# Scores of each attention group issued inside the preceding weight tile, first block

**Profile.** The page is one execution under the profiler, slowest core; times in us unless marked ns, Lnnn a source line. Parts: engine busy times, 40 slices in busy tenths (PEclk is TensorE's granted clock), DMA queues, the critical chain, the costliest instruction groups (busy, mean ns, idle before and its releaser), DMA issues.

```text
span 3383.2 us, 36703 instructions
## 1 busy us (share of the span) xinstructions
PE 3082.9 (91%) x14580; PEld 2318.7 (69%) x14580; DVE 1385.6 (41%) x2593; ACT 981.9 (29%) x1626; POOL 283.8 (8%) x499
## 2 busy tenths in 40 slices
PE   4859998878999889999999997899999999999997
PEld 4757455545748668888888785677777765555686
DVE  3276622223132344545555424314544542333533
ACT  5212001113222253332222225324444441111321
POOL 3213400123000000000000000000000000000000
PEclk8979998879999989999999998899999999999899
DMA  6334521223333344445555423232222222121333
GB/s 150 93 94 135 102 72 49 73 63 89 105 127 98 107 130 151 135 133 174 183 180 175 172 94 105 69 92 79 70 69 72 69 58 61 56 58 55 110 96 106
DMA packets 439331, 347.42 MB, mean 103 GB/s; under 512 B 71872, under 2 KB 389504, under 8 KB 434944
## 3 DMA queue, kind: packets, MB, share of 16 engines
q1 hardware_dynamic: 406688, 242.12, 25.3%
q0 software_dynamic: 32480, 103.00, 10.1%
HBM read 321.99 MB, written 22.02 MB: 102 GB/s over the span
## 4 chain that ended last, share of the span: by engine, by line
PE 87%; DVE 6%; ACT 4%; issue 2%; DMA 1%; POOL 0%; DVEq 0%; SPq 0%; ACTq 0%; POOLq 0%
PE bank L3042 52%; PE bank L3077 15%; PE bank L3052 5%; PE bank L1962 1%; PE bank L2013 1%; PE bank L1989 1%; PE bank L2073 1%; PE bank L2034 1%; ACT work L3108 1%; ACT X L3121 1%; PE bank L591 1%; PE bank L534 1%; PE bank L1931 1%; PE bank L555 0%; PE bank L532 0%
## 5 line engine op out<-in xcount | busy, mean ns | idle before, releaser
L3175 DVE TENSOR_TENSOR ring_parts<-ring,ring_hi 128x1024 fp32r<-128x1024 f32 (+1 forms) x344 | 414.0, 1215 | 792.8 <-ACT ring_hi L3131 789.7
L3131 ACT ACTIVATE ring_hi<-ring 128x1024 fp32r<-128x1024 f32 (+1 forms) x344 | 358.5, 1054 | 639.2 <-DMA ring<-in_w_in 334.7
L3042 PE MATMUL bank<-A_parts,ring_hi 128*128 128x512 f32 x1072 | 438.9, 409 | 23.4 <-DVE ring_parts L3175 13.5
L3042 PE MATMUL bank<-B_parts,ring_hi 128*128 128x512 f32 (+1 forms) x1112 | 439.0, 395 | 4.5 <-DVE X_parts L3163 4.5
L3042 PE MATMUL bank<-A,ring 128*128 128x512 f32 x960 | 432.4, 609 | 4.6 <-DVE A L2315 4.6
L3042 PE MATMUL bank<-X_parts,ring_hi 128*128 128x512 f32 x1040 | 407.6, 392 | 0.0
L3042 PE MATMUL bank<-A_parts,ring_parts 128*128 128x512 f32 (+1 forms) x944 | 371.6, 394 | 0.0
L3042 PEld LDWEIGHTS bank<-A,ring 128*128 128x128 f32 x960 | 187.4, 197 | 233.7 <-issue 227.9
L3077 PE MATMUL bank<-ring_hi,A_parts 128*128 128x512 f32 x768 | 301.0, 392 | 8.7 <-DVE B_parts L3182 8.7
L3042 PE MATMUL bank<-B_parts,ring_parts 128*128 128x512 f32 (+1 forms) x784 | 306.0, 390 | 0.0
L3077 PE MATMUL bank<-ring_hi,B_parts 128*128 128x512 f32 x768 | 300.9, 392 | 1.8 <-DVE A_parts L3182 1.8
(11 more groups left out here) (476 smaller groups left out, 3851.2 us busy)
## 6 DMA issues: line engine op xcount, KB each, us to landing
ring<-in_w_in SPq DMA_DIRECT2D x288, 512.0 KB, 3.7
ring<-in_w_out SPq DMA_DIRECT2D x96, 512.0 KB, 3.7
work<-in_w_ada POOLq DMA_DIRECT2D x96, 512.0 KB, 4.8
ring<-in_w_in SPq DMA_DIRECT2D x48, 256.0 KB, 3.6
ring<-in_w_mem_kv SPq DMA_DIRECT2D x16, 512.0 KB, 4.1
x_keep<-X POOLq DMA_DIRECT2D x8, 1024.0 KB, 4.8
X<-x_keep POOLq DMA_DIRECT2D x8, 1024.0 KB, 8.7
X<-in_x SPq DMA_DIRECT2D x4, 1024.0 KB, 14.5
```

The lines of the kernel that those rows point to most:

```text
L3042: mm = nc.tensor.matmul(K.ps(st)[0:w, 0:t["n"]], lhsT=wp[:, j, :], rhs=columns(ap, kk), start=first, stop=end)
L3131: nc.scalar.activation(slot_view[key](ring_hi), slot_view[key](ring), ACT.Copy).then_inc(s_hi, 1)
L3175: nc.vector.tensor_tensor(slot_view[key](ring_lo), slot_view[key](ring), slot_view[key](ring_hi), ALU.subtract).then_inc(s_lo, 1)
```

**Old kernel.**

| | before |
|---|---|
| device time, median of 3 | 3380.38 us (3377.84 to 3382.25) |
| profiled execution | 3384.99 us |
| span in the trace | 3383.2 us |
| PE busy | 3082.9 us, 91% |
| PE weight load busy | 2318.7 us, 69% |
| DVE busy | 1385.6 us, 41% |
| ACT busy | 981.9 us, 29% |
| granted PE clock, mean | 0.943 |
| chain that ended last | PE 87%, DVE 6%, ACT 4%, issue 2%, DMA 1% |

**Reference program.**

```python
# diff_attention, one block of 128 queries, two score maps c = 0, 1 per head
s = jnp.einsum('bqhcd,bkhcd->bhcqk', qi, k).astype(jnp.float32) * scale
s = jnp.where(mask, s, MASK_VALUE)
p = jax.nn.softmax(s, axis=-1)
w = p[:, :, 0] - lam * p[:, :, 1]
return jnp.einsum('bhqk,bkhd->bqhd', w.astype(v.dtype), v)
...
o = rmsnorm(o, subln_g) * (1.0 - lambda_init)
# memory_attention
s = jnp.einsum('bqhd,bmhd->bhqm', q, mk).astype(jnp.float32) * (XATTN_HEAD_DIM ** -0.5)
p = jax.nn.softmax(s, axis=-1).astype(mv.dtype)
o = jnp.einsum('bhqm,bmhd->bqhd', p, mv)
```

**Change tried.** The first `at_s` of each group is taken out of the group and entered in `K.mids` for the tile ahead of it; every other step keeps its place. It concerns eleven tiles: q, k and v of heads 1 to 3, and the first two query tiles of the memory attention.

```diff
-    def attention_steps(n):
+    def attention_steps(n, scores=True):
         out = []
-        if n < len(units):
+        if scores and n < len(units):
             out.append(("at_s", n))
...
             if t_[0] == "tile":
-                while n < 4 * h + 4 * (i + 1) // len(tiles_):
+                upto, early = 4 * h + 4 * (i + 1) // len(tiles_), n
+                K.mids[t_] = [("at_s", n)]
+                while n < upto:
                     if n >= first and (n - first) % every == 0:
                         script.append(p2.pop(0))
-                    script += attention_steps(n)
+                    script += attention_steps(n, n > early)
                     n += 1
...
-    for st in script:
+    for st in script + [m for ms in K.mids.values() for m in ms]:
         kind = st[0]
```

**After the run.** The edit saved 1.1% of the run time.

| | before | after |
|---|---|---|
| device time, median of 4 each | 3380.07 us | 3341.72 us (3341.08 to 3343.45) |
| ratio, 95% interval | | 0.9887 (0.987 to 0.9905) |
| span in the trace | 3383.2 us | 3339.3 us |
| PE busy | 3082.9 us | 3064.9 us, 92% |
| DVE busy | 1385.6 us | 1385.3 us |

The change saves 38.4 us, 1.1%. The number of instructions is the same, 36703, and still PE's busy time is 18 us lower: a sign that something beside the waits has changed.

A forecast was written before the change was run, and what follows sets the result against it. The prediction took TensorE to set the end in the first block's attention stage, idling because of VectorE's order. Waits of 24.8 us plus 5 us of clock less 2 us of switches, some 28 us, gave 3352 us, range 3343 to 3364.

The forecast's parts named there:

- Waits removed: First block's attention: ten of eleven moved score steps lose the wait ahead of the transposes, 24.8 us in sum.
- the waits of such second units: Second unit of a pair in a group: its wait stays, 3.17 us each time.
- the waits grow with the row: Transposes opening a group: waits grow with the row, 2.53 us, and 2.22 and 2.67 us for the other two kinds.
- Middle of the tile long enough: Half a tile, about 7 us of TensorE work, exceeds the 2.5 us VectorE and ScalarE need, so transposes find operands ready.
- the slower outcome that I named: Middle scores wait inside the tile for rotary step or bank, clock falling in each tile, about 3390 us; slower 0.02.
- Switching out of and into a tile: Moved scores interrupt a tile's accumulation: 2 us charged for eleven switches.
- Clock given back: Tiles after waiting groups: the granted clock gives something back, 5 us over all groups, by estimate.

**Why the prediction was right in direction and too small in size.**

**The main cause.** In the kernel before, VectorE reduced the scores of attention unit n ahead of combining the softmax weights of unit n-1, and TensorE's transposes of unit n-1 waited for that combination. (A unit is one head and 128 queries; a group is what TensorE does between two weight tiles.) TensorE thus idled 2.1 to 2.7 us at the start of ten groups. With the scores half a tile earlier these ten waits are gone, and with them part of the time that TensorE ran at half clock. That VectorE's order was the cause, not the place of the scores, is shown both ways: swapping just those two steps in VectorE's queue, with the scores left behind the tile, gave 3343.2 us; moving the scores but holding VectorE back until the work ahead of the group was done gave 3382.0 us. The kernel before takes 3380.1 us, the changed one 3341.7 us.

**Waits removed: right for the ten, one more missed.** I summed ten waits to 24.8 us, and in the trace of the kernel before they are 24.8 us. Measured were 26.4 us (waits on the combination 43.6 us before, 17.2 us after). The other 1.6 us are the wait behind the scores of unit 15, the second of its group. I had taken the waits of such second units to be 3.17 us each and to stay; of the five, three are that long, one is 2.23 us, and that of unit 15 was 4.72 us before and 3.16 us after. I had also said that the waits grow with the row. They depend on the row of the scores and on that of the combination: 2.22 us for rows of 256 and 128, 2.53 us for 128 and 512, 2.67 us for 384 and 256. ScalarE was why the wait of unit 15 was longer than its like. In its timeline of the kernel before, the copy of a query tile, which may not overwrite queries still in use, stood ahead of unit 14's exponentials until the scores of unit 15 had been computed:

```profile
736.59 0.60 ACT L650 ACTIVATE work<-bank 128x512 f32<-128x512 f32 x1 [29.74 <-PE bank L555]
737.20 1.28 ACT L719 ACT_TABLE_LOAD   x1
738.50 0.61 ACT L719 ACTIVATE work<-work,par 128x384 f32<-128x384 f32 x1
...
739.11 0.60 ACT L719 ACTIVATE work<-work,par 128x384 f32<-128x384 f32 x1
```

After the change those exponentials are ahead of the copy in ScalarE's queue and begin at 683.73 us, inside the tile. With only VectorE's order swapped the copy still stood ahead of them, and the wait stayed at 4.72 us. The load of the function table takes 1.28 us; the Trainium skill ("ScalarE: Activation LUTs", What ACT_TABLE_LOAD costs) gives about 1283 ns for it, and the trace agrees. The same section adds a drain of about 1380 ns for every switch; in the lines above none shows, as the copy ends at 737.19 us, the load begins at 737.20 us and the exponential at 738.50 us.

**Middle of the tile long enough: right.** The combination of unit 4 ended at 543.9 us, 4.7 us ahead of its use. No score step inside a tile waited for the rotary step or for a bank, so the slower outcome that I named did not come about.

**Switching out of and into a tile: charged too high.** I charged 2 us for eleven switches. A tile of key columns and its scores took 14.57 us with the scores in the middle (534.05 to 548.62) and, with VectorE's order swapped instead, 14.47 us with the scores behind it (532.12 to 546.59), both at full clock. That is 0.1 us each, some 1.1 us for eleven.

**Clock given back: the step that failed.** I put it at 5 us. In the stage TensorE's busy time fell by 15.7 us at the same work, and that is net of the switches, so the clock gave back about 17 us in the profiles: half-clock time went from 99.0 to 51.2 us, the granted clock from 0.84 to 0.91. The medians differ by 38.4 us, which beside the 26.4 us of waits leaves 12 us, net of the switches too. I had put clock less switches at 3 us. That half clock came from the idling is shown by the run that left every order as it was and only put matmuls of constants into the ten waits. The transposes still came 3.59 us behind the scores (3.58 us before), and yet it took 3366.9 us, 13.6 us less than the 3380.5 us beside it, with 51.2 us at half clock. With 24.8, 17 and less 1 the sum would have been 41 us, against 42.0 us in the stage and 38.4 us in the medians. The levels are 0.5 and 1.0 of full speed in the trace's records. The Trainium skill ("TensorE: Matmul & The Clock Gate", Part 1) names them as 1.2 GHz after idling and 2.4 GHz under load; the trace agrees that there are two levels and that one is half the other.

The reason for the size was in the profile before. I compared two tiles, 0.93 over 14.9 us and 1.00 over 14.0 us, and took the second for one behind a denser stretch. It was not: the group ahead of it held waits of 2.67 and 3.17 us, and the 18.1 us ahead of it ran at 0.72. Comparing tiles, I priced only what is lost in the tile behind a wait, 0.9 us between these two, and missed the larger loss inside the groups. From the end of a value tile to the start of the next query tile the granted clock was 0.64 over 14.4 us and 0.72 over 18.1 us. There the fall from the first wait slowed the second unit's scores (2.08 us against 1.13 us at full clock) and the rotary matmuls (3.55 us against 1.88 us). After the change one of these stretches ran at 1.00 over 10.8 us, although its wait of 3.16 us is still there, and the other at 0.80 over 8.7 us.

**What stays open.** The stage became 42.0 us shorter, and the medians differ by 38.4 us. Two profiles of the kernel before agree on the stage to 0.1 us but differ by 2.8 us ahead of it and 3.1 us behind it, which is enough to cover the 3.6 us; whether the change costs a little further on was not tested.

**What to carry to other kernels.**

- A wait that names a producer may be a matter of what stands ahead of that producer in its engine's queue. Here TensorE waited for a combination at 543 us whose inputs had been ready at 521 us. Moving the blocker earlier (3341.7 us) and swapping it with the producer (3343.2 us) gave the same time within the noise; the swap touches one engine's order alone.
- When waits of 2 to 3 us recur every 15 to 25 us on TensorE, price them by the granted clock of the whole stretch between them, short steps included, and not by the next large tile alone. Here the waits were worth 26 us, and the clock, net of the switches, 12 us by the medians and 16 us by the profiles on top.
- When a stage is moved, ask about every piece that it moves past. In three groups the scores passed a piece of another branch as well as half a tile, and that piece alone hid the whole wait.

**What the runs showed of the hardware.**

With ten waits of 2.1 to 2.7 us in place, TensorE spent 99.0 us of a 314.7 us stage at half clock. Filling these waits down to between 0.2 and 0.8 us with matmuls of constants left 51.2 us, with the other waits, 2.3 to 4.8 us long, still there. In that run the clock stayed at 1.00 from 522.2 to 586.0 us, although a wait of 3.11 us lies in this stretch; in the changed kernel a stretch of 10.8 us that holds a wait of 3.16 us ran at 1.00 too. So a single wait of about 3 us does not always lower the clock, while shorter ones can: in the kernel before, the tile behind a wait of 2.53 us ran at 0.93, and with this wait filled down to 0.63 us it ran at 1.00.

Here a microsecond at half clock did not cost half a microsecond. In the filled run the half-clock time fell by 47.8 us and the stage by 14.5 us; in the changed kernel it fell by as much and TensorE's busy time by 15.7 us. TensorE is idle for part of that time: a half-clock stretch of the kernel before, from 591.8 to 602.0 us, holds a wait of 3.17 us.

Half-clock time in the stage repeated exactly between two executions of one kernel (99.0 us twice), while ahead of the stage it varied from 54.6 to 81.9 us.
